# Softmax normalisation moved from the attention weights to the attention values

**Profile.** How to read it: one execution, slowest core, us unless ns; L and a number is a source line. 1 busy time by engine, 2 the same in 40 slices (tenths; PEclk the granted TensorE clock), 3 DMA queues, 4 the chain that set the end, 5 groups by cost and what they waited for, 6 DMA issues and landing times.

```text
span 1048.1 us, 26359 instructions
## 1 busy us (share of the span) xinstructions
PE 1005.0 (96%) x10790; PEld 927.3 (88%) x10790; DVE 524.6 (50%) x1173; ACT 444.9 (42%) x983; POOL 362.6 (35%) x318
## 2 busy tenths in 40 slices
PE   5999999999999998998899999999999999999997
PEld 4899989899998776776797999999999999999996
DVE  5500000077016666666647846788888888800003
ACT  4433323354444444544423245555555555711112
POOL 2164333342233342600342256333423334043340
PEclk9999999999999999999999999999999999999999
DMA  9986756244401000002332362133242332333322
GB/s 350 393 287 231 248 191 215 92 125 145 145 35 58 13 14 13 14 22 76 114 102 89 117 204 81 42 94 107 80 120 81 98 102 68 84 100 87 89 56 86
DMA packets 118180, 122.29 MB, mean 117 GB/s; under 512 B 5396, under 2 KB 102848, under 8 KB 115656
## 3 DMA queue, kind: packets, MB, share of 16 engines
q1 hardware_dynamic: 112864, 111.86, 33.2%
q10 hardware_dynamic: 5224, 9.10, 2.6%
HBM read 108.33 MB, written 15.23 MB: 118 GB/s over the span
## 4 chain that ended last, share of the span: by engine, by line
PE 86%; DVE 7%; ACT 3%; issue 2%; POOL 1%; ACTq 1%; DVEq 0%; POOLq 0%
PE ps L1857 61%; PE ps L2467 21%; PE ps L2216 2%; DVE s_sb L1479 1%; PE ps L2116 1%; DVE s_sb L1513 1%; ACT x_sq L842 0%; DVE xn L1291 0%; POOL w_lo L658 0%; DVE Pb L1450 0%; DVE y_sb L1840 0%; POOL w_lo L810 0%; ACTq L828 0%; PE ps L1864 0%; PE ps L2006 0%
## 5 line engine op out<-in xcount | busy, mean ns | idle before, releaser
L658 POOL TENSOR_TENSOR w_lo<-w_raw,w_hi 128x2048 fp32r<-128x2048 f32 x23 | 106.1, 4613 | 230.6 <-ACT w_hi L852 212.5
L1857 PE MATMUL ps<-hh,w_hi 128*128 128x274 f32 x832 | 175.9, 294 | 1.5 <-DVE hl L1301 0.7
L1857 PE MATMUL ps<-hl,w_hi 128*128 128x274 f32 x832 | 172.8, 290 | 1.0 <-DVE al L1799 1.0
L1857 PE MATMUL ps<-hh,w_lo 128*128 128x274 f32 x832 | 173.2, 290 | 0.0
L1857 PEld LDWEIGHTS ps<-hh,w_hi 128*128 128x128 f32 x832 | 131.5, 189 | 11.6 <-issue 9.8
L1857 PEld LDWEIGHTS ps<-hl,w_hi 128*128 128x128 f32 x832 | 131.5, 189 | 1.2 <-DVE al L1799 1.2
L1857 PEld LDWEIGHTS ps<-hh,w_lo 128*128 128x128 f32 x832 | 131.6, 190 | 0.8 <-issue 0.8
L804 POOL TENSOR_TENSOR ws_lo<-w_raw,ws_hi 128x512 fp32r<-128x512 f32 x63 | 80.6, 1293 | 145.1 <-DVE ps L1717 130.6
L2467 PE MATMUL ps<-th,ws_hi 128*128 128x274 f32 x336 | 97.5, 290 | 0.0
L2467 PE MATMUL ps<-tl,ws_hi 128*128 128x274 f32 x336 | 97.4, 290 | 0.0
L2467 PE MATMUL ps<-th,ws_lo 128*128 128x274 f32 x336 | 97.1, 289 | 0.0
(11 more groups left out here) (427 smaller groups left out, 2271.3 us busy)
## 6 DMA issues: line engine op xcount, KB each, us to landing
w_raw<-in_w_ffn_in SPq DMA_DIRECT2D x44, 512.0 KB, 5.0
w_raw<-in_w_in SPq DMA_DIRECT2D x42, 512.0 KB, 5.2
ada_l<-in_w_ada SPq DMA_DIRECT2D x16, 1024.0 KB, 6.6
ada_w<-in_w_ada SPq DMA_DIRECT2D x8, 1024.0 KB, 14.0
w_raw<-in_w_ffn_out SPq DMA_DIRECT2D x16, 384.0 KB, 4.0
w_raw<-in_w_ffn_out SPq DMA_DIRECT2D x16, 320.0 KB, 3.4
g_d<-gst SPq DMA_DIRECT2D x16, 274.0 KB, 2.4
gring<-g_d SPq DMA_DIRECT2D x16, 274.0 KB, 3.5
```

What stands on the lines that cost most here:

```text
L658: pool.tensor_tensor(w_lo[:, s, 0:cols], w_raw[:, s, 0:cols], w_hi[:, s, 0:cols].bitcast(F32), ALU.subtract).then_inc(lo_done, 1)
L1857: return pe.matmul(out, lhsT, rhs, start=start, stop=stop)
```

**Timings so far.**

| | before |
|---|---|
| time, median of 3 | 1053.02 us (1050.67 to 1053.05) |
| the profiled execution: its own time, its span | 1049.86 us, 1048.1 us |
| busy in the span: TensorE, VectorE, ScalarE | 96%, 50%, 42% |
| stretch 330 to 420 us: TensorE, VectorE, ScalarE busy | 82.90, 58.64, 41.93 of 90 us |
| stretch 420 to 516 us: TensorE, VectorE, ScalarE busy | 88.19, 61.18, 46.90 of 96 us |
| granted TensorE clock, share of full speed | 0.996 |

**Task.**

```python
s = jnp.einsum('bqhd,bkhd->bhqk', q, k).astype(jnp.float32) * (HEAD_DIM_A ** -0.5) + bias[None]
s = jnp.where(valid[None, None, None, :], s, NEG_INF)
p = jax.nn.softmax(s, axis=-1)
return jnp.einsum('bhqk,bkhd->bqhd', p.astype(v.dtype), v)
```

**Change tried.** The weights are no longer multiplied by the reciprocal of their row sum. Instead VectorE scales an identity matrix by it (`rsd`, rows by rows, for each of the two heads), and TensorE multiplies a matrix of ones with `rsd`, which leaves in PSUM, beside the values, a tile in which column r holds the reciprocal of row r in every one of a head's 64 partitions. ScalarE copies the values to SBUF as before, and VectorE, in a new step `v_values`, multiplies the copy by that tile. The transposes wait for the exponential (`p_done`) and not for the scaling; `o_ev`, for which the next scores wait, now comes from VectorE.

```diff
+        rsd = at("rsd", [P, 2, P], LO + 6976)
...
-                act.activation(oaT[:, hp, c0:c0 + rows_], ps[:, 6, 0:rows_], ACT.Copy).then_inc(o_ev, 1)
+                act.activation(oaT[:, hp, c0:c0 + rows_], ps[:, 6, 0:rows_], ACT.Copy).then_inc(o_copied, 1)
...
             def v_scale(hp, t, e):
-                rows_, n = scored(t)
+                rows_ = TILES[t][1]
                 i = 2 * (hp * KS + t) + e + 1
                 dve.wait_ge(p_done, i)
                 dve.reciprocal(rsum[0:rows_, e, 2:3], rsum[0:rows_, e, 0:1]).then_inc(rs_inv, 1)
                 dve.wait_ge(rs_inv, i)
-                v = s_sb[0:rows_, e, 0:n]
-                sts(v, v, rsum[0:rows_, e, 2:3], None, ALU.mult).then_inc(p_scaled, 1)
+                sts(rsd[0:rows_, e, 0:rows_], ident[0:rows_, 0:rows_], rsum[0:rows_, e, 2:3], None, ALU.mult).then_inc(p_scaled, 1)
+
+            def v_values(u):
+
+                hp, p = divmod(u, 32)
+                if p - 1 in A_PV:
+                    t = A_PV.index(p - 1)
+                    c0, rows_ = TILES[t]
+                    o = oaT[:, hp, c0:c0 + rows_]
+                    dve.wait_ge(o_copied, hp * KS + t + 1)
+                    tt(o, ps[:, 6, 2 * P:2 * P + rows_], o, ALU.mult).then_inc(o_ev, 1)
...
             for g in range(16 * NR_):
                 rnd, p = divmod(g, 16)
                 a, b = 2 * rnd, 2 * rnd + 1
+                if not 3 <= p < 13:
+                    v_values(g)
...
                 if 3 <= p < 13:
                     for n in (a, b):
                         (v_level_p, v_level_x)[(p - 3) % 2](n, (p - 3) // 2)
+                        if n == a:
+                            v_values(g)
...
             def transposes(hp, t, e):
                 rows_ = TILES[t][1]
-                pe.wait_ge(p_scaled, 2 * (hp * KS + t) + e + 1)
+                pe.wait_ge(p_done, 2 * (hp * KS + t) + e + 1)
...
                 if t == TT:
                     pe.wait_ge(vc_in, hp * 16 + 16)
+                pe.wait_ge(p_scaled, 2 * (hp * KS + t) + 2)
+                for e in range(2):
+                    mm(ps[part[e], 6, 2 * P:2 * P + rows_], ones[0:rows_, 0:DH], rsd[0:rows_, e, 0:rows_])
```

More of the change, by code:

```diff
@@ L277, in build @@
         kc_in, vc_in, kct_mm, kct_ev, own_ev = [sem(n) for n in ("kc_in", "vc_in", "kct_mm", "kct_ev", "own_ev")]
-        s_mm, s_biased, p_done, p_scaled, pt_mm, pt_ev, o_mm, o_ev, own_mm, rs_inv, saved = [sem(n) for n in (
-            "s_mm", "s_biased", "p_done", "p_scaled", "pt_mm", "pt_ev", "o_mm", "o_ev", "own_mm", "rs_inv", "saved")]
+        s_mm, s_biased, p_done, p_scaled, pt_mm, pt_ev, o_mm, o_copied, o_ev, own_mm, rs_inv, saved = [sem(n) for n in (
+            "s_mm", "s_biased", "p_done", "p_scaled", "pt_mm", "pt_ev", "o_mm", "o_copied", "o_ev", "own_mm", "rs_inv", "saved")]
         up_in, zx_done, td_done, up_mm, up_ev, kkr_done, kksq, kk_mm, kkv, rkk, kkb_mm, kk_ready = [sem(n) for n in (
```

**Predicted.** It took TensorE, busy about nine tenths of the time, and its hand-overs, mostly from VectorE, as the bound. Terms of -6 + 3.5 + 3 us meant no change beyond scatter: 1052.5 us, between 1047 and 1057.

**After the run.** The edit hardly moved the run time (+0.29%).

The changed kernel took 1054.46 us (median of 14 runs) against 1052.20 us for the kernel before (14 runs): ratio 1.0029, 95% interval 1.0018 to 1.0041, so slower by 0.29%, or 1.9 to 4.3 us. (The two medians by themselves lie 2.3 us apart, a quotient of 1.0021, inside the interval.) The profiled span is 1052.8 us against 1048.1 us. Executions of one kernel fall into groups by the mean granted TensorE clock (in a later series the kernel before took 1049.1 to 1050.8 us at 0.996 to 0.998, and 1052.2 to 1053.4 us at 0.991 to 0.995), so a median moves with the number of runs in each.

The account below looks back on a forecast made before the run.

Parts of the forecast that it names:

- the right three terms: In the attention stage: TensorE's dropped wait for scaled weights -6 us, added products +3.5 us, next scores' new wait +3 us.
- VectorE's recurrence pieces would limit what is gained: TensorE, once past the transposes, mostly waits for VectorE's next recurrence piece, already 10.1 us, so only half comes back.
- the forecast of no change: Whole kernel: no change that can be told from the scatter, 1052.5 us; chance of within 0.3% 0.42.
- The gain: Before the transposes, TensorE's wait for scaled weights goes: 24 waits, 12.1 us in sum, half gained, about 6 us.
- The products: On TensorE, two products per tile, recorded as four instructions, 0.2 us for the four, about 3.5 us over 20 tiles.
- The late release: Next tile's scores wait for ScalarE's copy, then VectorE's product: 0.2 to 0.4 us at 12 of 20 tiles, 3 us.
- VectorE's piece for tile b: On VectorE, the multiplication, some 0.28 us, delays the recurrence piece for b, most of it hidden.
- The faster outcome that the prediction named: Nearly all old wait gained, new one hidden: some 8 us less TensorE idle against 3.5 us of products, about 1047.5 us.

**Why the prediction was wrong.**

**The cause.** The kernel became slower by 0.29% because the gain of dropping the scaling from the path (4.7 us in the stage) was paid for twice. The two added products per query tile cost TensorE 5.0 us (4.4 us beside the multiplication). VectorE's multiplication of the values, which now has to end before the next tile's scores may overwrite the PSUM bank, costs 4.4 us (3.8 us beside the products). Each was measured by itself, in the stage and by leaving the other out. With only the wait and the scaling changed the kernel took 1045.63 us against 1050.79 us for the kernel before in the same series, ratio 0.9949 (0.9933 to 0.9965). With the products added it was 0.9993 (0.9981 to 1.0005), with the multiplication added instead 0.9999 (0.9986 to 1.0011). Either part alone uses up the gain; both together make the loss.

**What held.** The prediction named the right three terms and the right place. It held that the stage is set by TensorE's work and by its hand-overs from VectorE, and both were needed to explain the runs. It held that the scores would wait for the multiplication at 12 of the 20 tiles, and the profile after shows 12 such waits. It held that VectorE's recurrence pieces would limit what is gained. The measured time lies inside the range of 1047 to 1057 us, but the forecast of no change, with a time of 1052.5 us, missed the direction: the difference is small and clear of the scatter. The time also stood 0.5 us below the median of 1053.02 us known for the kernel before, though the sum behind it came to +0.5 us; it rests on a base near 1052 us that is not given.

**What failed: the size of all three terms, each towards a better result.** The sum forecast was -6 us for the wait, +3.5 us for the products and +3 us for the late release of the bank, or +0.5 us. Measured in the stage, one after the other, they were -4.7, +5.0 and +3.8 us, or +4.1 us. In the other order the multiplication costs 4.4 us and then the products 4.4 us.

- *The gain, 6 us forecast, 4.7 us measured.* The base of the estimate was wrong. It took 12.1 us in 24 waits as TensorE's idle time before the transposes. But this profile counts the matmul queue (PE) and the weight load (PEld) apart, and one stop of TensorE often shows on both. The 17 waits of PEld (7.6 us) and the 7 of PE (4.5 us) are not different gaps: each of the 7 ends at the same instant as one of the 17. In the trace of before:

```profile
398.24 0.20 PEld L2216 LDWEIGHTS ps<-ident,s_sb 128*128 128x128 f32 x2 [1.22 <-DVE s_sb L1513]
...
398.24 0.33 PE L2216 MATMUL ps<-ident,s_sb 128*128 128x128 f32 x1 [1.08 <-DVE s_sb L1513]
```

  The two lines are one stop, at the same instant, for the same instruction of VectorE. The true base was at most 7.6 us, and 4.7 us of it came back. In the second of the four pairs of heads three quarters of the gain (0.98 of 1.32 us) came from this one place, where the transposes of the third tile fall between two rounds of the recurrence. So half of 12.1 us came near the truth by a wrong route.

- *The products, 3.5 us forecast, 5.0 us measured (4.4 us beside the multiplication).* I put the four recorded instructions at about 0.2 us, or 0.18 us for the mean of the 20 tiles. The trace shows TensorE's later work pushed back by 0.22 to 0.33 us at each tile, 0.25 us in the mean. Nothing hid it, though VectorE was waited for nearby: these products stand between a finished recurrence piece and the product with the values, where TensorE had nothing to wait for. After:

```profile
414.61 0.44 PE L1871 MATMUL ps<-rsd,ones 128*64 128x128 f32 x4
...
414.88 1.04 PE L1871 MATMUL ps<-pt_sb,vtok 128*64 128x128 f32 x16
```

  The trace of before held the size already. There sixteen such instructions keep the next piece waiting from 412.90 to 413.92, which is 1.02 us, or 0.26 us for four:

```profile
412.90 1.09 PE L1857 MATMUL ps<-pt_sb,vtok 128*64 128x128 f32 x16
413.92 0.68 PE L1857 MATMUL ps<-XX,ATs 64*64 64x64 f32 x16
```

  The Trainium skill, page "TensorE: Matmul & The Clock Gate", section "Back-to-back issue gap", gives a sustained spacing of about 81 ns for a pair of weight load and matmul at 128 columns, which would make an estimate of 0.32 us for four. The trace has 0.27 us (414.61 to 414.88) with two halves of the array in use; the measurement decides, and both lie above my 0.2 us.

- *The late release, 3 us forecast, 3.8 us beside the products and 4.4 us alone.* The forecast was 0.2 to 0.4 us at 12 of the 20 tiles, which is 2.4 to 4.8 us; 3 us was put down. Measured against the run that leaves the multiplication and the products out, the multiplication pushes the scores back by 0.20, 0.36 and 0.43 us at three of the five tiles of each pair of heads, 3.9 us over the kernel. So the wait itself was sized too low. The forecast also said that most of the delay of VectorE's piece for tile b would be hidden, and the traces do not show it to cost: the remaining 0.5 us of the multiplication alone lies at two pieces behind a short scaling that took 0.70 and 0.67 us in place of 0.29 us beside an operation of GpSimd, and the products alone bring about the same.

The scores wait in the whole bank. Yet the first of the three that wait, with 256 columns, would end just short of the columns in which the reciprocals stand (256 to 383); the other two, with 384 and 512 columns, write over them. The Trainium skill, page "PSUM — Partial Sum Buffer", section "PSUM bank collisions raise a hardware error", asks that engines be kept apart by bank and quadrant, and not by address. The kernel does so here; no run of this study let the two accesses overlap, so the rule itself was not seen at work.

**The faster outcome that the prediction named**, nearly all of the wait gained and the new wait hidden, for about 1047.5 us, did not come: the gain was 4.7 us of a wait that was never 12 us, and the new wait did not hide.

What stays open is how the 4.7 us divide. With the whole change but the old order of waiting kept, the kernel stood at 1.0055 to before instead of 1.0029, so about 2.7 us hang on the wait. That leaves about 2.0 us for the shorter scaling, which no run isolated. What stopped TensorE for 0.27 us near the end of the stage in the changed kernel is open too.

**What to carry to other kernels.**

Moving a normalisation from a wide matrix to a narrow result takes it off one engine's path, but spreading per-row factors into another layout has a price; where TensorE is nine tenths busy, two small products per tile cost here as much (4.4 to 5.0 us) as the wait that they replaced (4.7 us). Look at what the evicting step releases: an operation put between the copy and the release delays the next user of the bank, even if the engine that does it has time. And before a wait is put into a sum, see whether the views PE and PEld show the same gap; take one of them, and line up the same instructions of the two traces to see each term by itself.

**What the hardware showed beside this.**

In the kernel before, the first of the two scalings of 128x384 on VectorE took 0.42 us in the first and last pair of heads, and 0.81 and 0.80 us in the two between, each time while GpSimd ran a two-input operation on SBUF:

```profile
442.94 1.35 POOL L741 TENSOR_TENSOR oal<-qk,oah 128x548 fp32r<-128x548 f32 x1
443.70 0.80 DVE L1513 TENSOR_SCALAR s_sb<-s_sb,rsum 128x384 f32<-128x384 f32 x1
...
490.62 0.42 DVE L1513 TENSOR_SCALAR s_sb<-s_sb,rsum 128x384 f32<-128x384 f32 x1
```

The scaling that starts at 443.70 ends at 444.50, some 0.2 us after GpSimd's end at 444.29. The Trainium skill, page "SBUF — State Buffer", section "SBUF: two separate sides", describes a port pair that VectorE and GpSimd share, held by one of them for a whole instruction; these rows agree with it, but no run was made to test it. The short scaling of the identity differs in this way too: with the products and the multiplication left out one of them started 0.10 us ahead of GpSimd's operation and took 0.29 us; with only the products left out the same one started 0.09 us behind it and took 0.70 us. The slow scaling lengthened the longest wait before and so raised the gain: at that place TensorE won 0.98 us in the second pair of heads and 0.59 us in the first.

In one execution (the whole change with the old order of waiting) the granted clock was 0.50, the 1.2 GHz level, from 481 to 484 us, just after 2 us in which TensorE was busy for 1.45 us, and 0.98 in the 6 us behind. In the changed kernel TensorE was busy for 1.23 of the 2 us from 477 to 479 us and the clock stayed at 1.00, so these rows do not show what made it fall. The stretch took some 1.4 us more than in the changed kernel. In a difference of 4 us that is a third, so the clock of the stretch has to be read before two traces are compared.
